# Tokens of a hierarchical MoE sorted by group on the chip and run through their own group's experts, in tiles of 128 slots, with the context's feed-forward placed ahead of it

## The chip, the cores and the metric

The kernel runs on one core of a Trainium2 chip, in one launch. The core's engines work beside each other and are tied by semaphores: TensorE (PE) multiplies, VectorE (DVE) and ScalarE (ACT) work on elements, GpSimd (POOL) does some of that too, and SyncE (SP) starts the transfers that bring weights from HBM. The metric is the device time of one execution in microseconds (us), here the median of the runs.

## The reference, cut to what matters

Two transformer blocks on 256 tokens of width 1024. Block one: three mixers (differential attention, retention, memory attention), merged through `w_o`, layer norm, and a mixture of experts with two levels. Block two, of two layers, modulates with vectors made from `c` and `c_ctx` (`c @ mod_w`, 1024x9216 for each layer), and has half feed-forwards of width 2816, window attention and a Fourier mix. In the first of its layers the 256 context rows take a feed-forward of their own with the weights of the latent one. Context rows do not depend on block one.

```python
# hier_moe: 4 groups of 4 experts
p_top, g_idx = lax.top_k(softmax(t @ w_rg + b_rg), 1)      # one group for a token
sel = take_along_axis(e_logits, g_idx)                       # that group's 4 logits
pe_top, e_idx = lax.top_k(softmax(sel), 2)                   # two experts of the 4
combine = sum(one_hot(g_idx * 4 + e_idx, 16) * w_tok)
for e in range(16):
    h = silu(t @ w1[e]) * (t @ w3[e])          # w1, w3: 1024 x 512, w2: 512 x 1024
    out = out + combine[:, e:e + 1] * (h @ w2[e])

# second block, layer 0
mod_lat = silu(c) @ mod_w[0] + mod_b[0];  mod_ctx = silu(c_ctx) @ mod_w[0] + mod_b[0]
x     = post_norm_update(x,     0.5 * swiglu(modulate(x, mod_lat, 0), ffn_wi, ffn_wo), ...)
ctx_s = post_norm_update(ctx_s, 0.5 * swiglu(modulate(ctx_s, mod_ctx, 0), ffn_wi, ffn_wo), ...)
```

The group of a token is known only at run time; `combine` is zero in all but two of 16 columns.

## The kernel before, in words

All data are f32. A product of matrices is made as three passes in a rounded format (float32r): each operand is split into `hi` and `lo`, and hi·hi, hi·lo and lo·hi are summed in a bank. Weights come in **pieces** of 128x2048 f32 (1 MB), about 340 of them. SP fetches each into one of 4 `raw` slots, ACT rounds it to `hi` (L245), DVE subtracts to get `lo` (L254), 4 slots for each half (`RAW_SLOTS`, `SPLIT_SLOTS`). One piece serves 24 matmuls of 128x512 (L412, L1690, L1717) or 48 of 128x256 (L468).

Each stage of the network is a `Stage` with a generator for each engine; `Program.run` writes the order in which every engine goes through the stages, and nothing else sets it. SP's order is the order of pieces, with other transfers that a stage asks for (`load_later`) sorted in by a key. A stage may be **paced** into another: `Pace` takes one step of it at each of so many ticks.

A `FeedForward` of n chunks takes 256 hidden columns in a chunk: two up pieces (L1690, 48 matmuls), SiLU on ACT (L1735), the product on DVE (L1760, and L1762 where the row's `combine` weight is multiplied in), 4 transposes (L1701), `ht_hi` on ACT (L1740), `ht_lo` on DVE (L1768), and one down piece (L1717, 24 matmuls). The MoE, `moe`, is such a stage with 32 chunks: all 256 tokens pass through all 16 experts. The others, `ctx_ffn`, `x_ffn0`, `x_ffn2`, `x_ffn3` and `x_ffn5`, have 11 chunks. Between two of them stand a residual and layer norm (DVE, L1199, L1201, L1105), the multiplication by gain rows (L1156, L1158), and an `Lhs` stage: the tokens transposed on PE (L322) and split (L343, L346, L374).

A `Modulation` stage fetches `mod_w` in blocks of 512 KB into two slots. DVE multiplies each by the vector's columns and adds (L1525, L1527: 4 instructions of 128x512 a block for one vector, 8 for two). A chunk of 512 columns has four blocks, and matmuls with ones (L1574, L1577) then sum over partitions. Layer 0 has 18 chunks, the first 6 for both vectors.

The order before: memory attention (`k_mem`, `q_mem`, `mem`, `gate2`, `br2`), differential attention, retention, `w_o` and norm, x transposed, `Router`, `moe` with `mod0` (18 chunks) paced in and the context's transposes `ctx_t` in its ending, `ctx_ffn` with 6 chunks of layer 1 (`mod1a`), `x_ffn0` with 6 (`mod1b`), window attention, `x_ffn2` with 6 (`mod1c`), `x_ffn3`, Fourier mix, `x_ffn5`.

Of the kernel before, what the change touches and what calls it, by code (L numbers as in the profile page):

```python
# [8 lines left out]
F32R = mybir.dt.float32r  # L9
ALU = mybir.AluOpType  # L10
# [3 lines left out]
P = 128  # L14
BANK = 512
# [15 lines left out]
N_ROUTE = N_GROUPS + N_EXPERTS  # L31
D_FF_EXPERT = 512
# [11 lines left out]
def constants():  # L44
# [10 lines left out]
    for h in range(RET_HEADS):  # L55
# [19 lines left out]
           "ident": np.eye(P), "index": np.tile(np.arange(N_GROUPS), (P, 1)),  # L75
           "r_fold": np.tile(np.eye(N_GROUPS + N_EXPERTS), (2, 1))}
# [20 lines left out]
class Seat:  # L97
# [3 lines left out]
    def __init__(self, tally, engine):  # L101
        self.tally, self.e = tally, engine
        self.raised, self.seen, self.prev, self.next, self.state, self.own = {}, {}, None, 0, {}, {}

# [26 lines left out]
    def dma(self, dst, src, sem, *names):  # L131
        self.tally.used.add(sem)
        self.e.dma_start(dst, src).then_inc(self.tally.sems.get(sem), 16)
# [53 lines left out]
class Kernel:  # L187
# [91 lines left out]
    def load_weights(self, s):  # L279

        for n, stage, part in sorted(self.loads, key=lambda x: x[0]):
            if stage is None:
                s.wait_ge(("lo", n - RAW_SLOTS))
                slot = n % RAW_SLOTS
                for i, (view, src) in enumerate(self.pieces[n][0]):
                    s.dma(view(self.m["raw"][:, slot, :]), src, f"raw{slot}", ("raw", n))
# [4 lines left out]
class Lhs(Stage):  # L291
# [22 lines left out]
    def pe(self, s):  # L314
        s.wait_ge(("ld", "ident"))
        for t in range(NT):
            for j, use in enumerate(self.use):
                ps = self.k.ps(use[0])
                s.wait_ge(self.ready[t], self.k.empty(use))
                for i in range(2):  # L320
                    kk = 2 * j + i
                    last = s.e.transpose(ps[:, i * SEQ + t * P:i * SEQ + t * P + P],  # L322
                                         self.src[:, t, kk * P:kk * P + P], self.m["ident"][:])
                s.then_inc(last, "pe_turn", (self.name, "turned", j, t))
        s.mark((self.name, "turned"))
        yield

    def act(self, s):
        for j, use in enumerate(self.use):
            ps, (h, l) = self.k.ps(use[0]), self.parts(j)  # L330
            if self.affine is None:
                s.wait_ge((self.name, "turned", j, NT - 1), self.free)
                s.then_inc(s.e.activation(h, ps[:], ACT.Copy), "act_out", (self.name, "hi", j))
                continue
            if j % 2 == 0:
                continue
            scale, shift = self.affine
            s.wait_ge((self.name, "turned", j, NT - 1), *self.affine_ready, *self.scratch_free)
            if j >= 2:
                s.wait_ge((self.name, "lo", j - 2))  # L340
# [2191 lines left out]
```

## Time and profile before

| | before |
|---|---|
| median of 3 runs | 2332.93 us (2330.33 to 2333.35) |
| profiled execution, its time | 2338.05 us |
| its span | 2336.3 us |
| mean granted TensorE clock over it | 0.962 |
| PE busy | 2171.5 us, 93% |
| DVE busy | 1547.7 us, 66% |
| ACT busy | 999.2 us, 43% |
| HBM read | 450 MB, 193 GB/s over the span |

A stage's stretch is read from the chain of waits, between the last matmul or transpose of one stage and that of the next. Within a stretch, the busy time of PE beside its length says whether another engine or a transfer held it. The time of the profiled execution is 1.75 us above its span and 5.1 us above the median of the runs.

### The profile page before, as it was taken

The numbers are of one execution on the slowest core, as the hardware profiler recorded it, in microseconds if no ns is written. First come the engines' busy times: TensorE is split into PE (matmuls) and PEld (weight loads), VectorE is DVE, ScalarE is ACT, GpSimd is POOL, SyncE is SP. The second block draws the span as 40 slices with busy tenths as digits, with TensorE's granted clock in tenths as the row PEclk, the third lists the DMA queues.
The fourth block names the chain that finished last, engine by engine and source line by source line (L and its number), as shares of the span: only waits on it lengthen the run. The fifth ranks groups of instructions, "written<-read, shape, count | busy, mean of one in ns | idle before, by whom it ended". The sixth has DMA issues, their size and how long they took to land.

```text
span 2336.3 us, 25965 instructions
## 1 busy us (share of the span) xinstructions
PE 2171.5 (93%) x10414; PEld 1803.8 (77%) x10414; DVE 1547.7 (66%) x1929; ACT 999.2 (43%) x1187; POOL 93.2 (4%) x118
## 2 busy tenths in 40 slices
PE   6999899889999999999999899868899899978997
PEld 6988688767888888887888788656788688867885
DVE  3354755678888877756776767787767664466454
ACT  3444544443333334445433434446444444344442
POOL 0000000100000000000000000026000000000000
PEclk9999799989999999999999999979999999988998
DMA  7365155547776777764885677420587465524550
GB/s 278 109 210 198 37 180 172 183 146 259 246 250 234 245 257 269 258 213 163 277 277 186 239 265 253 148 69 19 180 275 265 162 199 194 179 86 162 189 189 36
DMA packets 295767, 452.97 MB, mean 194 GB/s; under 512 B 12608, under 2 KB 191040, under 8 KB 295648
## 3 DMA queue, kind: packets, MB, share of 16 engines
q1 hardware_dynamic: 289360, 434.68, 54.5%
q0 software_dynamic: 5600, 14.48, 2.1%
q10 hardware_dynamic: 688, 2.16, 0.2%
q8 instruction: 83, 1.36, 0.2%
q14 instruction: 36, 0.29, 0.0%
HBM read 450.22 MB, written 1.05 MB: 193 GB/s over the span
## 4 chain that ended last, share of the span: by engine, by line
PE 74%; DVE 15%; DMA 4%; ACT 4%; issue 2%; POOL 1%; SPq 0%; ACTq 0%; DVEq 0%
PE bank L1690 33%; PE bank L1717 16%; PE bank L412 12%; PE bank L468 5%; DMA b<-in_mod_w 4%; DVE lo L254 4%; DVE b L1527 2%; PE bank L1701 2%; POOL work L863 1%; DVE bn L1105 1%; PE bank L322 1%; ACT hi L245 1%; DVE xt_lo L374 1%; DVE work L1199 1%; PE bank L1577 1%
## 5 line engine op out<-in xcount | busy, mean ns | idle before, releaser
L254 DVE TENSOR_TENSOR lo<-raw,hi 128x2048 fp32r<-128x2048 f32 x342 | 779.2, 2285 | 367.5 <-ACT hi L245 367.0
L245 ACT ACTIVATE hi<-raw 128x2048 fp32r<-128x2048 f32 x342 | 651.1, 1909 | 367.5 <-PE bank L1717 251.2
L1690 PE MATMUL bank<-hi,xt_hi 128*128 128x512 f32 x1392 | 558.3, 401 | 10.0 <-DVE xt_lo L374 7.2
L1690 PE MATMUL bank<-hi,xt_lo 128*128 128x512 f32 x1392 | 548.1, 394 | 0.0
L1690 PE MATMUL bank<-lo,xt_hi 128*128 128x512 f32 x1392 | 547.9, 394 | 0.0
L1690 PEld LDWEIGHTS bank<-hi,xt_hi 128*128 128x128 f32 x1392 | 265.3, 191 | 64.9 <-issue 9.8
L1690 PEld LDWEIGHTS bank<-hi,xt_lo 128*128 128x128 f32 x1392 | 264.8, 190 | 57.2
L1690 PEld LDWEIGHTS bank<-lo,xt_hi 128*128 128x128 f32 x1392 | 265.2, 191 | 53.4 <-issue 0.5
L1717 PE MATMUL bank<-hi,ht_hi 128*128 128x512 f32 x696 | 222.3, 395 | 6.3 <-DVE ht_lo L1768 6.3
L1717 PE MATMUL bank<-lo,ht_hi 128*128 128x512 f32 x696 | 220.1, 392 | 0.0
L1717 PE MATMUL bank<-hi,ht_lo 128*128 128x512 f32 x696 | 219.4, 391 | 0.0
L1740 ACT ACTIVATE ht_hi<-bank 128x512 fp32r<-128x512 f32 x87 | 52.0, 598 | 347.4 <-PE bank L1701 347.4
L1527 DVE SCALAR_TENSOR_TENSOR b<-b,cvec 128x512 f32<-128x512 f32 x196 | 144.5, 750 | 39.6 <-DMA b<-in_mod_w 35.6
L1735 ACT ACTIVATE b<-bank 128x256 f32<-128x256 f32 x174 | 66.5, 384 | 235.9 <-PE bank L1690 235.9
L1717 PEld LDWEIGHTS bank<-hi,ht_hi 128*128 128x128 f32 x696 | 130.8, 189 | 35.7 <-DVE ht_lo L1768 7.4
L1717 PEld LDWEIGHTS bank<-hi,ht_lo 128*128 128x128 f32 x696 | 131.7, 189 | 27.8
L1717 PEld LDWEIGHTS bank<-lo,ht_hi 128*128 128x128 f32 x696 | 131.5, 189 | 27.4
L1527 DVE SCALAR_TENSOR_TENSOR decay<-b,cvec,decay 128x512 f32<-128x512 f32 x126 | 94.6, 750 | 63.6 <-DMA b<-in_mod_w 61.1
L412 PE MATMUL bank<-hi,xt_hi 128*128 128x512 f32 x320 | 129.3, 404 | 5.9 <-DVE xt_lo L374 3.7
L412 PE MATMUL bank<-lo,xt_hi 128*128 128x512 f32 x320 | 127.5, 399 | 0.0
L412 PE MATMUL bank<-hi,xt_lo 128*128 128x512 f32 x320 | 127.1, 397 | 0.0
L1768 DVE TENSOR_TENSOR ht_lo<-bank,ht_hi 128x512 fp32r<-128x512 f32 x87 | 59.6, 685 | 82.5 <-ACT ht_hi L1740 82.5
(297 smaller groups left out, 2438.4 us busy)
## 6 DMA issues: line engine op xcount, KB each, us to landing
raw<-in_ffn_wi SPq DMA_DIRECT2D x220, 512.0 KB, 4.8
b<-in_mod_w SPq DMA_DIRECT2D x144, 512.0 KB, 5.9
raw<-in_w SPq DMA_DIRECT2D x128, 512.0 KB, 4.4
raw<-in_ffn_wo SPq DMA_DIRECT2D x55, 1024.0 KB, 4.9
raw<-in_w_in SPq DMA_DIRECT2D x40, 1024.0 KB, 5.1
raw<-in_w SPq DMA_DIRECT2D x32, 1024.0 KB, 4.9
raw<-in_w_branch SPq DMA_DIRECT2D x12, 1024.0 KB, 5.0
raw<-in_w_mem_kv SPq DMA_DIRECT2D x8, 1024.0 KB, 7.5
```

What stands on the lines that cost most here:

```text
L245: s.then_inc(s.e.activation(self.m["hi"][:, n % SPLIT_SLOTS, 0:used], self.m["raw"][:, n % RAW_SLOTS, 0:used], ACT.Copy), "act_hi", ("hi", n))
L254: s.then_inc(s.e.tensor_tensor(self.m["lo"][:, n % SPLIT_SLOTS, 0:used], self.m["raw"][:, n % RAW_SLOTS, 0:used], self.m["hi"][:, n % SPLI ...
L322: last = s.e.transpose(ps[:, i * SEQ + t * P:i * SEQ + t * P + P], self.src[:, t, kk * P:kk * P + P], self.m["ident"][:])
L412: last = s.e.matmul(ps[:], a[:, kk, tok], b[:, j, :], start=(kk == 0 and i == 0), stop=(kk == KD - 1 and i == 2))
L468: last = s.e.matmul(out, b[:, kk % KH, cols], a[:, kk, :], start=(kk == 0 and i == 0), stop=(kk == KD - 1 and i == 2))
L1527: ins = s.e.scalar_tensor_tensor(out=out, in0=w, scalar=col, in1=out, op0=ALU.mult, op1=ALU.add)
L1690: last = s.e.matmul(ps[:], a[:, kk, tok], b[:, j, :], start=(kk == 0 and p == 0), stop=(kk == KD - 1 and p == 2))
L1701: last = s.e.transpose(self.k.ps(use[0])[:, j * SEQ + t * P:j * SEQ + t * P + P], self.hidden[:, i % 2, t, j * P:j * P + P], self.m["ident ...
L1717: last = s.e.matmul(self.k.ps(2 * t + half)[:], a[:, j, t * P:t * P + P], w[:, j, half * BANK:(half + 1) * BANK], start=(i == 0 and j == 0 ...
L1735: s.then_inc(s.e.activation(self.gated[:, i % 2, t, :], self.k.ps(self.use[i][t][0])[:, F_CHUNK:], ACT.Silu), "act_out", (self.name, "gate ...
L1740: s.then_inc(s.e.activation(self.m["ht_hi"][:, i % 2, :, :], self.k.ps(self.turns[i][0])[:], ACT.Copy), "act_out", (self.name, "hi", i))
L1768: s.then_inc(s.e.tensor_tensor(self.m["ht_lo"][:, i % 2, :, :], self.k.ps(use[0])[:], hi.bitcast(F32), ALU.subtract), "dve_out", (self.nam ...
```

## The change

**Routing to slots.** `Slots` ranks each token within its group: matmuls of a constant 128x128 matrix ("before": ones above the diagonal) with the one-hot groups count the tokens ahead of it. The group with the most tokens is moved to the last place, where it gets two tiles of 128 slots; each of the other three has at most 128 tokens and gets one. So `N_TILES` is 5. Permutation matrices `perm` (tokens by slots) and `perm_t` (slots by tokens) are made with comparisons and transposes, and `w_slot` holds each slot's four expert weights. The order of the groups is written as integers, which SP reads into registers; weights of an expert are then fetched from an address that a register gives.

**Gather, experts, spread.** `SplitTokens` splits x into `x_hi` and `x_lo`. `Gather` makes the transposed tokens of a tile with matmuls against `perm` (32 a tile, 128 columns each). `Experts` runs 12 experts, those of the first three places, each over one tile: tokens are now the stationary side and weights the moving one, so that every matmul still has 512 columns. One expert takes 6 pieces (4 up, 2 down) with 12 matmuls each, and 4 transposes. After four experts the sum of a tile is split and spread back to tokens by `perm_t`: 8 matmuls, added to x. `LastGroup` is a `FeedForward` of 8 chunks over the two tiles of the last place (256 slots), with the spread (16 matmuls), the residual and the norm at its end.

**Order.** `ctx_t` goes ahead of `w_o` and `ctx_ffn` directly behind it. Into `ctx_ffn` go x's transposes in two halves (`LhsByPairs`, after the first up pieces), the router, `Slots`, `mod0b` and `SplitTokens`, paced, and `gather0` in its ending. Then `experts`, `last`, `gain2`, `x0`, `x_ffn0`.

**Modulation.** `mod0` becomes four stages: `mod0a` (4 chunks, both vectors: 18 steps over the 18 ticks of `k_mem`, `q_mem`, `mem` and `gate2`), `mod0b` (2 chunks) in `ctx_ffn`, `mod0c` (4) in `last`, `mod0d` (8) in `x_ffn0`. Layer 1 becomes `mod1a` (9) in `x_ffn2` and `mod1b` (9) in `x_ffn3`. The key of `load_later` becomes a property of the stage (`lead`), for `mod0a` one piece earlier.

How it stands in the program. In matmuls of 512 columns, L1690 and L1717 had 4176 and 2088; now there are 3024 and 1512, and 576 (L1742) and 288 (L1765) in `Experts`. Transposes of hidden columns go from 348 to 252 and 48. The pieces are as many as before (341).

DVE in the memory heads, one head's softmax rows (st), before:

```order
L254 TENSOR_TENSOR lo<-raw,hi 128x2048 x7
L599 TENSOR_REDUCE st<-bank 128x1
L601 TENSOR_SCALAR st<-st 128x1
L599 TENSOR_REDUCE st<-bank 128x1
L601 TENSOR_SCALAR st<-st 128x1
L613 RECIPROCAL st<-st 128x1
L599 TENSOR_REDUCE st<-bank 128x1
L601 TENSOR_SCALAR st<-st 128x1
```

The same place after; `mg<-spare,cvec,mg` is the multiply-add of `mod0a`, which accumulates in `mg` from a block in `spare`:

```order
L654 TENSOR_REDUCE st<-bank 128x1
L656 TENSOR_SCALAR st<-st 128x1
L668 RECIPROCAL st<-st 128x1
L1939 SCALAR_TENSOR_TENSOR mg<-spare,cvec,mg 128x512 x4
L654 TENSOR_REDUCE st<-bank 128x1
L656 TENSOR_SCALAR st<-st 128x1
L668 RECIPROCAL st<-st 128x1
L1939 SCALAR_TENSOR_TENSOR mg<-spare,cvec,mg 128x512 x4
L654 TENSOR_REDUCE st<-bank 128x1
L656 TENSOR_SCALAR st<-st 128x1
L668 RECIPROCAL st<-st 128x1
L1939 SCALAR_TENSOR_TENSOR mg<-spare,cvec,mg 128x512 x4
L1946 TENSOR_TENSOR mg<-mg,row_c 1x512 x2
```

Between the rows of each head and query tile now stand four multiply-adds, and at a chunk's end the bias and the copy to `mod`.

SP, the fetches of weights at a place within the MoE before:

```order
L133 DMA raw<-in_w 128x2x1024
L133 DMA b<-in_mod_w 128x2x512
L133 DMA raw<-in_w 128x4x256 x2
L133 DMA b<-in_mod_w 128x2x512
L133 DMA raw<-in_w 128x4x256 x2
L133 DMA b<-in_mod_w 128x2x512
L133 DMA raw<-in_w 128x2x1024
L133 DMA b<-in_mod_w 128x2x512
L133 DMA raw<-in_w 128x4x256 x2
L133 DMA b<-in_mod_w 128x2x512
L133 DMA raw<-in_w 128x4x256 x2
```

SP at the start of the MoE after: the loads of the group order, the arithmetic on registers (ISA), and fetches from a register's address:

```order
L139 DMA raw<-in_ffn_wo 128x2x1024 x2
L293 TENSOR_LOAD order
L293 ISA x2
L293 TENSOR_LOAD order
...
L139 ISA
L139 DMA raw<-in_w 128x4x512
L139 ISA
L139 DMA raw<-in_w 128x4x512 x3
L139 ISA
L139 DMA raw<-in_w 128x4x512
...
L139 DMA raw<-in_w 128x2x1024 x2
L139 ISA
L139 DMA raw<-in_w 128x4x512
```

The up pieces are now fetched whole (4 blocks of 512 columns) where they were two fetches of 256 columns each, and no modulation stands between them.

PE at the end of `w_o` (L412) before, with x's transposes (L322) and the router:

```order
L412 MATMUL bank<-lo,yt_hi 128x512
L412 MATMUL bank<-hi,yt_lo 128x512
L322 MATMUL bank<-ident,x 128x128 x16
L1319 MATMUL bank<-xt_hi,r_w 40x256
L1321 MATMUL bank<-xt_lo,r_w 20x256
L1318 MATMUL bank<-xt_lo,r_w 20x256
L1319 MATMUL bank<-xt_hi,r_w 40x256
```

The same place after (L467 is `w_o`, L2107 the first up piece of `ctx_ffn`, L337 the first half of x's transposes):

```order
L467 MATMUL bank<-lo,yt_hi 128x512
L467 MATMUL bank<-hi,yt_lo 128x512
L2107 MATMUL bank<-hi,xt_hi 128x512
L2107 MATMUL bank<-lo,xt_hi 128x512
...
L2107 MATMUL bank<-lo,xt_hi 128x512
L2107 MATMUL bank<-hi,xt_lo 128x512
L337 MATMUL bank<-ident,x 128x128 x8
L2107 MATMUL bank<-hi,xt_hi 128x512
L2107 MATMUL bank<-lo,xt_hi 128x512
```

24 matmuls of `ctx_ffn` now stand between the last matmul of `w_o` and the first transpose of the normed x.

The diff, its core:

```diff
+class Slots(Stage):            # planned: ranks, permutations, order of the groups
...
+            for k in range(N_TILES):
+                s.then_inc(s.e.tensor_scalar(self.m["perm"][:, t, k * P:k * P + P], self.m["count"][:], float(k * P), slot,
+                                           ALU.add, ALU.is_equal), "dve_out", (self.name, "placed", t))
...
+class Gather(Stage):
...
+            for j in range(KH):
+                kk = q * KH + j
+                for t in range(NT):
+                    last = s.e.matmul(self.k.ps(use[0])[:, j * P:j * P + P], x[:, t, kk * P:kk * P + P],
+                                      self.m["perm"][:, t, self.tile * P:self.tile * P + P], start=(t == 0),
+                                      stop=(t == NT - 1))
...
+class Experts(Stage):
...
+                for q, n in enumerate(self.n_up[i, part]):
+                    wh, wl = self.k.halves(n, KH)
+                    s.wait_ge(self.lhs.tile(g, q), ("hi", n), ("lo", n))
...
+                        for p, (a, b) in enumerate(((hi, wh), (hi, wl), (lo, wh))):
+                            last = s.e.matmul(ps, a[:, kk, cols], b[:, j, :], start=(kk == 0 and p == 0),
+                                              stop=(kk == KD - 1 and p == 2))
...
+            elif what == "spread":
+                for t in range(NT):
...
+                    for h, y in enumerate(self.y):
+                        last = s.e.matmul(self.k.ps(use[0]), self.m["perm_t"][:, i, t * P:t * P + P],
+                                          y[:, part * BANK:(part + 1) * BANK], start=(h == 0), stop=(h == 1))
...
     def load_later(self, stage, i):
-        self.loads.append((len(self.pieces) + RAW_SLOTS + SPLIT_SLOTS - 1.5, stage, i))
+        self.loads.append((len(self.pieces) + stage.lead, stage, i))
...
+    def expert(self, s, name, place, e):
+        return self.k.d[name][0][bass.ds(s.groups[place] * PER_GROUP + e, 1)].rearrange("e (k p) n -> p (e k) n", p=P)
...
-        go(self.begin, self.mem_t, self.v_mem, self.x_t, self.k_mem, self.q_mem, self.mem, self.gate2, self.yt2,
-           self.br2)
+        go(self.begin, self.mem_t, self.v_mem, self.turn_rows, self.x_t)
+        pace = Pace(chain(self.mod0a), self.mod0a.steps(), 18)
+        for _ in chain(self.k_mem, self.q_mem, self.mem, self.gate2):
+            pace.tick()
+        pace.rest()
+        go(self.yt2, self.br2)
...
-        go(self.rows_ln1, self.turn_rows, self.router_weights, self.merged_t, self.w_o, self.x1, self.gain1)
+        go(self.rows_ln1, self.load_context, self.router_weights, self.merged_t, self.ctx_t, self.w_o)
...
-        pace = Pace(chain(self.mod0, self.load_context), self.mod0.steps() + 1, 3 * self.moe.n - 12)
-        for what in steps(self.moe):
+        pace = Pace(routing(), self.mod0b.steps() + 6, 3 * self.ctx_ffn.n - 6)
+        for what in steps(self.ctx_ffn):
             if what == "early":
-                for _ in router:
+                next(x1, None)
+            elif what == "second":
+                for _ in x1:
                     pass
+                go(self.gain1, self.rows_ln2)
...
+                go(self.gathers[0])
...
+        for what, i, part in steps(self.experts):
+            if what == "gather":
+                go(self.gathers[i])
+            else:
+                next(last)
+        pace = Pace(chain(self.mod0c), self.mod0c.steps(), 3 * self.last.n - 3)
...
+        go(self.gain2, self.x0)
...
-        paced(self.x_ffn0, chain(self.mod1b), self.mod1b.steps(), ending=[self.fold_ctx, self.ctx1])
+        paced(self.x_ffn0, chain(self.mod0d), self.mod0d.steps(), ending=[self.fold_ctx, self.ctx1])
...
-        paced(self.x_ffn2, chain(self.mod1c), self.mod1c.steps())
+        paced(self.x_ffn2, chain(self.mod1a), self.mod1a.steps())
...
-        go(self.rows_10, self.x_ffn3, self.fold_4, self.x4, self.gain_4, self.fourier, self.rows_11)
+        paced(self.x_ffn3, chain(self.mod1b), self.mod1b.steps())
```

## Rows read from the trace of the kernel before

**Rows 1.** The page: busy us of the engines, share of the span, instructions.

```profile
PE 2171.5 (93%) x10414; PEld 1803.8 (77%) x10414; DVE 1547.7 (66%) x1929; ACT 999.2 (43%) x1187; POOL 93.2 (4%) x118
```

**Rows 2.** Windows by stage: start:end us, length, each engine's busy us, clock, DMA share, GB/s.

```profile
48.01:94.09 46.08, 46.06 (x384) 45.86 (x383) 18.26 (x11) 18.23 (x17) 0.00 (x0) 1.00 0.48 172
94.09:111.82 17.73, 16.36 (x81) 13.78 (x82) 5.28 (x24) 10.29 (x32) 0.00 (x0) 1.00 0.01 4
474.31:490.83 16.52, 7.24 (x33) 5.78 (x33) 12.06 (x24) 8.47 (x16) 0.00 (x0) 0.71 0.20 64
490.83:1064.80 573.97, 566.09 (x2586) 466.86 (x2587) 440.67 (x531) 225.67 (x206) 11.57 (x23) 0.99 0.70 242
1064.80:1266.32 201.52, 196.92 (x903) 163.39 (x901) 143.54 (x155) 84.94 (x82) 4.03 (x8) 0.97 0.73 245
1266.32:1467.26 200.94, 193.78 (x903) 161.18 (x901) 141.09 (x155) 84.94 (x82) 3.05 (x6) 0.98 0.69 234
1664.14:1849.05 184.91, 184.74 (x822) 150.51 (x823) 130.34 (x126) 80.00 (x76) 3.97 (x8) 1.00 0.74 250
1867.92:2049.95 182.03, 182.03 (x810) 150.38 (x811) 96.22 (x73) 77.55 (x71) 1.09 (x2) 0.98 0.57 188
```

**Rows 3.** The chain of waits within x_ffn3: start us, us, what.

```profile
1887.80 5.49 PE bank L1690 x24
...
1898.73 5.44 PE bank L1690 x24
1904.61 5.47 PE bank L1690 x24
```

**Rows 4.** Groups by line and shape: busy us, mean ns, idle us before them.

```profile
L254 DVE TENSOR_TENSOR lo<-raw,hi 128x2048 fp32r<-128x2048 f32 x341 | 778.0, 2288 | 367.2 <-ACT hi L245 366.8
L245 ACT ACTIVATE hi<-raw 128x2048 fp32r<-128x2048 f32 x341 | 650.1, 1912 | 367.5 <-PE bank L1717 251.2 <-PE bank L412 109.6 <-PE bank L1690 6.0
...
L1527 DVE SCALAR_TENSOR_TENSOR b<-b,cvec 128x512 f32<-128x512 f32 x196 | 144.5, 750 | 39.6 <-DMA b<-in_mod_w 35.6
...
L1527 DVE SCALAR_TENSOR_TENSOR decay<-b,cvec,decay 128x512 f32<-128x512 f32 x126 | 94.6, 750 | 63.6 <-DMA b<-in_mod_w 61.1
...
L1768 DVE TENSOR_TENSOR ht_lo<-bank,ht_hi 128x512 fp32r<-128x512 f32 x87 | 59.6, 685 | 82.5 <-ACT ht_hi L1740 82.5
```

**Rows 5.** Windows of 20 us with the most bytes, columns as in the first windows.

```profile
0.00:20.00 20.00, 3.65 (x16) 3.28 (x16) 3.65 (x7) 6.16 (x7) 4.32 (x11) 1.00 0.93 342
1200.00:1220.00 20.00, 20.00 (x95) 16.64 (x94) 13.43 (x16) 8.78 (x8) 1.58 (x3) 1.00 0.95 311
```

**Rows 6.** DMA issues of the page: KB each, median us from issue to landing.

```profile
b<-in_mod_w SPq DMA_DIRECT2D x144, 512.0 KB, 5.9
...
raw<-in_w SPq DMA_DIRECT2D x32, 1024.0 KB, 4.9
...
raw<-in_w_o SPq DMA_DIRECT2D x4, 1024.0 KB, 7.9
```

**Rows 7.** Timeline of DVE in the memory heads: start us, us, instruction.

```profile
101.32 0.42 DVE L599 TENSOR_REDUCE st<-bank 128x1 f32<-128x256 f32 x1 [2.06 <-ACT b L627]
...
103.28 0.42 DVE L599 TENSOR_REDUCE st<-bank 128x1 f32<-128x256 f32 x1 [1.27 <-ACT b L627]
```

**Rows 8.** Chain of waits from ctx_ffn's end into x_ffn0.

```profile
1266.32 0.45 PE bank L1701 x4
...
1290.56 1.81 ACT hi L245
...
1294.60 0.17 DVE lo L254
...
1297.70 1.09 PE bank L1701 x4
```

**Rows 9.** Timeline of PE at ctx_ffn's end, clock at its lower level.

```profile
1260.30 1.05 PE L1717 MATMUL bank<-hi,ht_lo 128*128 128x512 f32 x2
...
1262.00 1.05 PE L1717 MATMUL bank<-lo,ht_hi 128*128 128x512 f32 x2
```

More of the change, by code:

```diff
@@ L316, in pe @@
         for t in range(NT):
[L317 to L324, printed above, removed]
+            for j in range(KD // 2):
+                self.turn(s, t, j)
@@ L1773, in dve, with dve_tail @@
                 yield what
+        self.dve_tail(s)
+        self.residual.norm.last(s)
+        s.mark((self.name, "dve"))
+    def dve_tail(self, s):
         for t in range(NT):
@@ new lines, in __init__ @@
+        self.router = Router(k, "router", self.x1, "router_weights")
+        self.slots = Slots(k, "slots", "router", [("ret", "dve"), ("ret", "pe")])
+        self.split_x = SplitTokens(k, "split_x", x, [("gain1", t) for t in range(NT)],
+                                   [("br1", "dve"), ("mod0b", "dve"), ("router", "logits")])
+        xt_free = [[("ctx_ffn", "up")]] * 2 + [[("experts", "up", n, 1)] for n in (3, 7, 11)]
+        self.gathers = [Gather(k, f"gather{i}", i, i % 2, "split_x", "slots", xt_free[i]) for i in range(N_TILES)]
@@ new lines, in __init__ @@
+        gathered = Gathered(k, self.gathers)
+        split = [("split_x", w, t) for w in ("hi", "lo") for t in range(NT)]
+        self.experts = Experts(k, "experts", gathered, x, split, (self.expert_up, self.expert_down), [("ctx_ffn", "pe")],
+                               "slots")
+        second = Residual(k, "res2", x, [("experts", "x")], 1.0, norm_before=centred(res_ctx.norm))
+        self.mod0c = Modulation(k, "mod0c", 0, range(6, 10), m["b2"][:], m["b4"][:], [("gather4", "pe"), ("mod0b", "pe")])
@@ L2380, in run, with routing @@
+        def routing():
+            for _ in router:
+                yield
+            next(slots)
+            yield
+            for _ in range(4):
+                next(mod0b)
+                yield
+            next(slots, None)
+            yield
+            yield from mod0b
+            yield from steps(self.split_x)
+        pace = Pace(routing(), self.mod0b.steps() + 6, 3 * self.ctx_ffn.n - 6)
+        for what in steps(self.ctx_ffn):
             if what == "early":
-                for _ in router:
-                    pass
+                next(x1, None)
+            elif what == "second":
+                for _ in x1:
+                    pass
+                go(self.gain1, self.rows_ln2)
+            elif what == "tick":
+                pace.tick()
@@ L2387, in run @@
                 pace.tick()
-        warm(ACT.Silu)
-        paced(self.ctx_ffn, chain(self.gain2, self.mod1a), self.mod1a.steps() + 1, ending=[self.x0])
+            elif what == "ending":
+                pace.rest()
+        go(self.gain2, self.x0)
         warm(ACT.Silu)
         go(self.rows_00)
-        paced(self.x_ffn0, chain(self.mod1b), self.mod1b.steps(), ending=[self.fold_ctx, self.ctx1])
+        paced(self.x_ffn0, chain(self.mod0d), self.mod0d.steps(), ending=[self.fold_ctx, self.ctx1])
```

714 lines of the change are left out of this document (570 added, 144 removed).

## The prediction

> **What bounds the kernel now.** I read the page first, then the chain of waits to cut the span into stages, then the windows of those stages, then groups and single rows. PE is busy for 2171.5 of 2336.3 us [rows 1]: it is the bound, and a stage costs what its matmuls cost plus what holds them up. In the MoE PE is busy 566.09 of 573.97 us, while DVE has 440.67, ACT 225.67, and the DMA share is 0.70 [rows 2]. A clean chunk, 72 matmuls of 512 columns and 4 transposes, takes 16.81 us (1887.80 to 1904.61), and 24 matmuls take 5.44, so 0.2267 each [rows 3]; 72 of them are 16.3, which leaves 0.5 for the transposes. The MoE is 32 such chunks (538 us), modulation's sums, the router and a boundary. DVE's main load is one `lo` of 2.288 us a piece, against 5.44 us of matmuls; ACT's is 1.912 [rows 4]. So weights arrive at 1 MB per 5.6 us, and neither DMA nor DVE is near its limit in a feed-forward.
>
> A boundary between two feed-forwards is not free: from the last transposes of `ctx_ffn` (1266.32) to the first of `x_ffn0` (1297.70) there are 31.4 us [rows 8], in which 72 matmuls and 16 transposes (18.4 us) can stand. So about 13 us are lost to the norm on DVE, which delays the `lo` of the next pieces. At the end of `w_o` it is worse: of 16.52 us PE works 7.24, at a mean clock of 0.71 [rows 2].
>
> The sum is made against the profiled execution, 2338.05 us, of which 1.75 lie around its span; it stands 5.1 us above the median.
>
> **Experts.** 32 chunks become 12 experts over 128 slots and 8 chunks over 256. An expert has 72 matmuls of 512 columns as a chunk has, so 864 matmuls are gone: 196 us at 0.2267. Added: 5 gathers of 32 matmuls with 128 columns. No row has such a matmul; 384 of 256 columns take 46.08 us, 0.12 each [rows 2], and 512 columns take 0.2267, so 128 would take 0.067 on the line through both, and at most 0.2267: 2.1 to 7.3 us a gather. I take 4.5 (nearer the lower end, plus waits for banks); four of them lie here, 18 us. The spreads of three groups are 24 matmuls of 512 columns, 5.4. PE then has 12 x 16.9 + 18 + 5.4 = 226 us.
>
> DVE: 6 x 2.288 = 13.7 an expert, `ht_lo` and the product at 0.685 each, and per group six spread or split instructions and two gather copies at about that (1.4 an expert): 16.5 us an expert, 198 in all, just under PE. The pieces are the third bound, and here the change asks for more: 72 pieces of 1.0486 MB in 226 us is 334 GB/s, where the MoE has run at 242 [rows 2]. The fullest windows moved 342 GB/s at a share of 0.93 and 311 at 0.95 [rows 5]. So the pieces take 221 us at 342 GB/s, 205 if that share rose to 1.00, and 243 at 311. Three bounds within 15% of each other do not overlap perfectly; I take 236, with 222 and 268 as the ends (the upper one is worked out below). The norm of `ctx_ffn` gives one boundary of 13 us: 249. `last` has 8 chunks of 16.8 with sums and waits of `mod0c`, 17.9 as in a stage of that load, 143. Together 392 against 574: **-182 us**.
>
> On transfers, the Trainium skill (DMA: Bandwidth & Descriptors, Measured) gives 341 GB/s for 1 MB transfers and more for larger ones, and its fit (Anatomy of one DMA) has 2.0 us fixed and the rest at 436 GB/s. The trace agrees with the first figure (342) and shows nothing of the second; by the second, with transfers overlapping, the pieces would take 173 us and not matter at all.
>
> **w_o to the end of ctx_ffn.** Before: 16.5 + 201.5 = 218 [rows 2]. After: no norm stands ahead of `ctx_ffn`'s first matmuls, so 11 x 16.81 = 185, x's transposes with their wait 4, sums of `mod0b` 1.5 and waits on it 3, router 2.5, the matmuls and transposes of `Slots` 3, `gather0` 4.5. DVE gets a chain of some 17 us of small instructions for routing and slots, in order with the `lo` it owes; DVE has 143.54 of 201.52 us busy there before [rows 2], so most of it is covered and I charge 8. Sum 211.5: **-6.5**. Without that cover it would be +2.5.
>
> **Memory attention.** `k_mem` and `q_mem` have room: DVE is busy 18.26 of 46.08 us [rows 2]. `mem` has not: it lasts 17.73 us at cycles of 1.96 us (101.32 to 103.28) [rows 7], DVE in line between `at`'s scores and its weights. About 9 of the 18 steps fall there, each a block for two vectors: 4 instructions of 0.750 [rows 4] at every second or third softmax row, about 3 us, and with a fetch of 5.9 us in two slots [rows 6] each block can't come faster than every 3 us. So a cycle of 2 becomes 4 to 5 for 9 steps: +25 us. Below, if half of it hides under softmax, +12; above, with each block waited for, +35. Reading the context before `w_o` puts `ctx_t`'s transposes and splits into the open, **+3**. Together **+28**.
>
> **x_ffn0.** Before, 200.94 [rows 2]: 185 of chunks, 3 of sums, 13 of boundary. After, `last` ends with y's split, 16 spread matmuls, the residual, the norm, `gain2`, then `x0`'s transposes and splits, and only then can a piece be multiplied. From the end of `w_o` to the MoE it was 16.5 with a router of 2.5 in it: 14, plus 3 for split and spread, plus 4 for the gain: 21. With 185, sums and waits of 34 paced steps (6.4) and 3 of idle clock this is 215: **+14**.
>
> **x_ffn2, x_ffn3.** 6 chunks of modulation before in `x_ffn2`, 9 after: DVE goes from 130.34 of 184.91 to about 150. `x_ffn3` had none (96.22 of 182.03 [rows 2]) and gets 9. DVE waited 35.6 + 61.1 us for blocks of `mod_w` before [rows 4], and DVE's waiting delays `lo`. In `x_ffn2` 36 fetches at 5.9 us are 212 us of landing in two slots. I take **+10** and **+16**; the low ends are +3 and +6 (the waits fall where DVE is idle), the high ones +20 each.
>
> **Sum.** -182 - 6.5 + 28 + 14 + 10 + 16 = -120.5, so 2217.5 by the profiled execution, 2212 by the median.
>
> **Rivals.**
>
> *The moved modulation hides and the pieces keep up* (0.20). For it: the low ends above are all within the rows; against it, DVE waits on `mod_w` today. -10 in the experts, -13 in `mem`, -7 and -10 in the last two: 40 less, 2172.
>
> *Slots of pieces bind the experts* (0.20). A `raw` slot is taken from issue until its `lo` is done: at the landing of 7.9 us that `w_o`'s pieces had [rows 6], 1.9 and 2.3 for the halves and 1.5 to issue, 13.6 us for a slot, 3.4 for a piece with four slots. 72 pieces are 245 us; with gathers and spreads in series 268, 32 more: 2244. Against it: 4.9 us was the landing of other 1 MB pieces [rows 6], which gives 2.7 a piece, covered.
>
> *PE falls to its lower clock in the experts* (0.04, the other side). 12 matmuls come per piece, half of what a piece gives now, so each late piece leaves a gap, and with gaps PE may be granted 1.2 GHz. The rows at that level show 4 matmuls in 1.70 us (1260.30 to 1262.00) [rows 9], 0.425 each, behind a wait for `DVE b`; 72 are 30.6, an expert 31.7, 380 + 23 = 403 instead of 236: 2379. It decides once an expert takes 27.7 us: 236 + 120 = 356, less 23, over 12. Against it, the mean clock is 0.97 to 1.00 in every feed-forward [rows 2], boundaries included. The Trainium skill (TensorE: Matmul & The Clock Gate, HAM oscillation) warns of this for products with 128 rows, whose engine waits for transfers between short bursts, and would give about this time; the trace has no stage with bursts so short.
>
> *No effect* (0.01): the experts save nothing since something else bound the MoE. PE's 566 of 574 us speaks against it.
>
> The forecast itself has 0.55.
>
> **How the numbers follow.** Likeliest: 2212. The low rival and the slots' rival are at 2172 and 2244, each with some spread, so 2170 to 2258 holds the main case and most of both; what is left out is the lower clock, mishaps of several kinds above 2258, and gains below 2170. About 0.2% (4.7 us) is what a measurement of this kernel can tell from no change. Faster 0.95, same 0.01, slower 0.04.
>
> **What would show it.** In the profile after: an expert of 19 to 20 us, with PE's idle time ended by `DVE lo` and behind it the fetch; 17.9 for a chunk of `last`; 40 to 45 us from `q_mem`'s last matmul to `gate2`'s first; no gap at `w_o`'s end; some 21 us without matmuls between `last` and `x_ffn0`; `x_ffn3` at 198. I am wrong if the experts run at their 16.9 us (too high by 10 or more), if PE shows its lower clock there, or if routing on DVE holds `ctx_ffn` far beyond 8 us.

## The result, and the profile after

The changed kernel takes 2308.05 us, median of four runs (2307.11 to 2309.3), against 2332.39 (2330.33 to 2333.35): a ratio of 0.9897, with an interval of 0.988 to 0.9914. It is faster by 24 us where 120 had been forecast: clear of the noise, and outside the range of 2170 to 2258. The profiled execution took 2309.3 us, its span is 2307.5.

The page of the changed kernel, the rows that answer to [rows 1] and [rows 6]:

```profile
PE 2057.1 (89%) x9742; PEld 1699.0 (74%) x9742; DVE 1551.0 (67%) x1938; ACT 997.9 (43%) x1164; POOL 94.5 (4%) x120
...
raw<-in_w SPq DMA_DIRECT2D x80, 1024.0 KB, 6.6
b<-in_mod_w SPq DMA_DIRECT2D x128, 512.0 KB, 6.0
```

PE lost 114 us of busy time and DVE none, and the span is only 29 us shorter. PE now stands idle for longer (250 us of the span instead of 165), and the mean granted clock is 0.936 instead of 0.962. To see where, I read both chains of waits and cut them at the last transposes of each stage. The times are those of the spans.

| stretch | before | after | difference | forecast |
|---|---|---|---|---|
| start to the end of `w_o` | 474.3 | 502.7 | +28.4 | +28 |
| to the end of `ctx_ffn`, first gather in it | 218.0 | 204.5 | -13.5 | -6.5 |
| MoE (experts and last group) | 574.0 | 422.1 | -151.9 | -182 |
| `x_ffn0` | 200.9 | 228.4 | +27.5 | +14 |
| attention and `x_ffn2` | 381.8 | 419.2 | +37.4 | +10 |
| `x_ffn3` | 200.9 | 245.2 | +44.3 | +16 |
| rest | 286.5 | 285.5 | -1.0 | 0 |

Windows of the changed kernel; the columns are those of [rows 2]:

```profile
94.40:111.80 17.40, 10.41 (x45) 7.95 (x44) 15.95 (x32) 2.62 (x8) 0.49 (x1) 0.72 0.56 168
...
738.85:755.70 16.85, 16.85 (x78) 13.91 (x77) 14.70 (x9) 12.49 (x8) 0.00 (x0) 1.00 0.97 347
755.70:782.87 27.17, 25.49 (x110) 21.70 (x109) 16.74 (x11) 13.68 (x10) 0.00 (x0) 0.81 0.71 260
...
1129.27:1174.01 44.74, 32.11 (x134) 25.68 (x133) 29.38 (x40) 20.42 (x27) 2.07 (x4) 0.85 0.29 94
...
1129.63:1358.08 228.45, 205.60 (x911) 166.20 (x910) 156.33 (x175) 89.33 (x90) 5.57 (x11) 0.96 0.66 226
...
1776.85:2022.02 245.17, 213.55 (x903) 171.29 (x902) 162.27 (x191) 86.20 (x85) 5.48 (x11) 0.91 0.64 221
```

The first row is the memory heads: in 17.4 us DVE is busy 15.95 and PE 10.41, where PE had 16.36 of 17.73 [rows 2]. The second is an expert without a gather or a spread beside it: PE is busy all of its 16.85 us at the full clock, with the DMA engines at a share of 0.97 and 347 GB/s. The third is an expert with a gather, 10.3 us longer, at a clock of 0.81. The fourth is the serial part from the last transposes of the last group to the first of `x_ffn0`, and the fifth is `x_ffn0` as a whole. The last is `x_ffn3`: PE is idle 31.6 us of 245.2, and at the clock of 0.91 its busy time is 213.55 us, where it is 202.22 in a run at 0.96 that is shown below.

The kernel before, from the last transposes of `ctx_ffn` to the first of `x_ffn0`:

```profile
1266.16:1297.70 31.54, 24.38 (x118) 20.05 (x116) 22.53 (x36) 17.90 (x23) 0.00 (x0) 0.94 0.17 50
```

So 13.2 of the 27.5 us that `x_ffn0` has gained stand in this serial part.

What DVE waited for in the changed kernel (us, times, longest):

```profile
DVE decay L1939 <- DMA b<-in_mod_w: 103.5, 39, 4.9
DVE spare L1939 <- DMA b<-in_mod_w: 38.6, 18, 4.3
DVE decay L1937 <- DMA b<-in_mod_w: 34.2, 10, 10.0
DVE spare L1937 <- DMA b<-in_mod_w: 16.1, 5, 7.1
```

With two smaller rows (5.2 and 3.8) this is 201 us; in the kernel before, the two rows of L1527 [rows 4] and two smaller ones (14.3) are 111. The chain of waits in `x_ffn3` after shows what hangs on it (start us, us, what):

```profile
1907.76 0.10 DVE decay L1946
...
1908.37 0.67 DVE ht_lo L2193
1909.04 2.20 DVE lo L260
1911.24 0.44 DVE b L2185 x2
1911.67 7.13 DMA b<-in_mod_w
...
1918.83 0.76 DVE decay L1939
...
1920.28 2.30 DVE lo L260
1922.60 0.37 SPq L139
...
1923.56 6.64 DMA b<-in_mod_w
```

The loop closes on itself: DVE finishes an instruction, only then is the next block of `mod_w` issued, it lands 6.6 to 7.1 us later, DVE multiplies, makes the `lo` that frees a `raw` slot, SP issues a piece and behind it the next block. There is no matmul in the loop; PE follows it. The DMA share of 0.64 in this stage says that the engines are not full. The reading is that the block is late because it was asked for late; the third slot below tests it.

### The profile page after: what moved, and what is told of

The parts are those of the page before. It is cut to its first block, busy times and chain, and to the rows that moved or that the text cites. A ratio compares the mean times of both kernels' runs of the same rounds, so it can differ in the third digit from the quotient of the medians.

```text
span 2307.5 us, 24742 instructions
## 1 busy us (share of the span) xinstructions
PE 2057.1 (89%) x9742; PEld 1699.0 (74%) x9742; DVE 1551.0 (67%) x1938; ACT 997.9 (43%) x1164; POOL 94.5 (4%) x120
## 4 chain that ended last, share of the span: by engine, by line
PE 54%; DVE 20%; DMA 14%; ACT 5%; issue 4%; POOL 1%; SPq 1%; DVEq 0%; ACTq 0%
PE bank L2107 16%; PE bank L467 12%; DMA b<-in_mod_w 12%; PE bank L2134 10%; DVE lo L260 7%; PE bank L1742 3%; PE bank L523 3%; PE bank L1765 2%; ACT hi L251 2%; DVE decay L1939 2%; DMA raw<-in_w 1%; POOL work L918 1%; PE bank L337 1%; DVE mg L1939 1%; PE bank L1644 1%
## 5 line engine op out<-in xcount | busy, mean ns | idle before, releaser
L2107 PE MATMUL bank<-hi,xt_hi 128*128 128x512 f32 x1008 | 403.5, 400 | 9.7 <-DVE xt_lo L396 9.7
L2107 PE MATMUL bank<-hi,xt_lo 128*128 128x512 f32 x1008 | 397.0, 394 | 0.0
L2107 PE MATMUL bank<-lo,xt_hi 128*128 128x512 f32 x1008 | 396.2, 393 | 0.0
L2134 PE MATMUL bank<-hi,ht_hi 128*128 128x512 f32 x504 | 176.4, 425 | 59.9 <-DVE ht_lo L2193 59.9
L2107 PEld LDWEIGHTS bank<-hi,xt_hi 128*128 128x128 f32 x1008 | 191.9, 190 | 49.7 <-issue 11.4
L2107 PEld LDWEIGHTS bank<-hi,xt_lo 128*128 128x128 f32 x1008 | 191.4, 190 | 41.6
L2107 PEld LDWEIGHTS bank<-lo,xt_hi 128*128 128x128 f32 x1008 | 191.9, 190 | 38.9 <-issue 0.2
L2134 PE MATMUL bank<-lo,ht_hi 128*128 128x512 f32 x504 | 170.2, 413 | 0.0
L2134 PE MATMUL bank<-hi,ht_lo 128*128 128x512 f32 x504 | 169.2, 411 | 0.0
L467 PE MATMUL bank<-hi,xt_hi 128*128 128x512 f32 x320 | 129.3, 404 | 6.0 <-DVE xt_lo L396 3.7
L467 PE MATMUL bank<-lo,xt_hi 128*128 128x512 f32 x320 | 127.4, 398 | 0.0
L467 PE MATMUL bank<-hi,xt_lo 128*128 128x512 f32 x320 | 126.9, 397 | 0.0
L1939 DVE SCALAR_TENSOR_TENSOR spare<-b,cvec,spare 128x512 f32<-128x512 f32 x84 | 62.5, 751 | 40.3 <-DMA b<-in_mod_w 38.6
L1742 PE MATMUL bank<-hi,xt_hi 128*128 128x512 f32 x192 | 77.2, 402 | 12.2 <-DVE lo L260 6.6
```

The costliest lines, as they stand in the source:

```text
L467: last = s.e.matmul(ps[:], a[:, kk, tok], b[:, j, :], start=(kk == 0 and i == 0), stop=(kk == KD - 1 and i == 2))
L1742: last = s.e.matmul(ps, a[:, kk, cols], b[:, j, :], start=(kk == 0 and p == 0), stop=(kk == KD - 1 and p == 2))
L1939: ins = s.e.scalar_tensor_tensor(out=out, in0=w, scalar=col, in1=out, op0=ALU.mult, op1=ALU.add)
L2107: last = s.e.matmul(ps[:], a[:, kk, tok], b[:, j, :], start=(kk == 0 and p == 0), stop=(kk == KD - 1 and p == 2))
L2134: last = s.e.matmul(self.k.ps(2 * t + half)[:], a[:, j, t * P:t * P + P], w[:, j, half * BANK:(half + 1) * BANK], start=(i == 0 and j == 0 ...
```

## The experiments

Stretches are named by their lengths as in the table. The expert stretch is from the last transposes of `ctx_ffn` to the first of the last group: 294.5 us in the changed kernel. In kernels that leave it alone it was 287.5 to 294.5, so a few us there mean nothing. The runs up to the two halves at the front are one execution each, and those of the last three have four or five; the kernel before, beside them, took 2330 to 2338 us, so differences below some 8 us between single runs are not told apart by the total.

**No fetches for the modulation.** This takes the wait away and leaves DVE's work.

```diff
+        if i >= 2:
+            return
-        s.wait_ge((self.name, "raw", i), "cvec", ...)
+        s.wait_ge((self.name, "raw", i % 2), "cvec", ...)
```

> All four stages of modulation fetch only their first two blocks of mod_w; VectorE multiplies the same two blocks again and again, so its work is unchanged and the vectors come out other than the reference's. Theory A (VectorE waits in its queue for blocks that two slots and a landing of 6 to 9 us bring too late): x_ffn2 falls from 228 to about 190, x_ffn3 from 245 to about 190, x_ffn0 from 228 to about 210, the memory heads lose half of their 28 us; in all 2308 becomes 2180 to 2220. Rival B (VectorE's added multiplications themselves hold the pieces): x_ffn2 and x_ffn3 stay above 215, in all above 2265.

Measured: 2223.1 us, 85 less. `x_ffn3` falls from 245.2 to 215.1, attention and `x_ffn2` from 419.2 to 388.4, `x_ffn0` from 228.4 to 219.4. The memory heads gave back 4 us of 28 only. So the total is 3 us above the range of theory A and 42 below the bound of rival B, and B falls as the bulk. Stage by stage A was too high: `x_ffn3` stays at 215, the bound that B had named, where A had said 190. What stays in the feed-forwards is about 14, 7 and 19 us, and the heads are another case. The last group falls too, from 131.5 to 125.0 us between its first and last transposes. The window from the first work of the heads to `gate2` in this run:

```profile
94.40:136.30 41.90, 33.05 (x143) 27.52 (x143) 33.03 (x74) 10.06 (x32) 0.49 (x1) 0.76 0.00 1
```

Nothing is fetched (a share of 0.00), DVE is busy for 33.03 us, and the stretch that took 17.7 [rows 2] takes 41.9.

**A third slot.** The same two theories against a third, that blocks and pieces compete for the rate.

```diff
-        self.slots = ring.rearrange("p (s k n) -> p s k n", s=2, k=2)
+        two = ring.rearrange("p (s k n) -> p s k n", s=2, k=2)
+        self.slots = [two[:, 0], two[:, 1]] + ([k.m["at"][:]] if name in ("mod0d", "mod1a", "mod1b") else [])
...
-        s.wait_ge((self.name, "read", i - 2), *(self.free if i < 2 else []))
+        s.wait_ge((self.name, "read", i - self.n_slots), *(self.free if i < self.n_slots else []))
```

> A third slot of 512 KB (in the buffer of the attention weights, free there) for the blocks of mod0d, mod1a and mod1b; nothing else. Theory A (round trip of a block against two slots): x_ffn2 and x_ffn3 fall by 15 to 30 us each, x_ffn0 by 5 to 15, in all 2240 to 2275. Rival C (the blocks compete with the pieces for the DMA engines' rate, whatever the slots): within 8 us of 2308. Rival B (VectorE's work): within 8 us as well.

Measured: 2236.5 us, 72 less. `x_ffn0` 217.1, attention and `x_ffn2` 390.5, `x_ffn3` 215.3. Its window of `x_ffn3`, and the largest of DVE's waits for a block in all of the run:

```profile
1732.72:1948.06 215.34, 202.22 (x902) 164.85 (x902) 164.15 (x189) 86.20 (x85) 5.46 (x11) 0.96 0.73 252
```

```profile
DVE decay L1940 <- DMA b<-in_mod_w: 19.0, 5, 9.2
```

All bytes are fetched, at 252 GB/s instead of 221, and `x_ffn3` is as long as in the run that fetched nothing (215.1). So the whole cost of the fetches there was their round trip against two slots, and neither the rate nor the bytes. DVE's waits for blocks fall from 201 to 45 us. Rival C is out, and so is B as the main cause.

**Half the bytes of the experts.** Each of the 72 pieces is fetched by half, so the result of the experts is another.

```diff
-[self.k.piece([(whole(BANK), self.up(i, part, q))]) for q in range(2)]
+[self.k.piece([(lambda r: whole(BANK)(r)[:, 0:2, :], lambda r, f=self.up(i, part, q): f(r)[:, 0:2, :])]) for q in range(2)]
```

> The 72 pieces of the 12 experts are fetched by half (512 KB each, the other half of the slot keeps older data, so the experts' result is another); all matmuls, halves and products stay. Theory D (pieces at the DMA limit have no reserve, and each gather, spread and boundary costs a late piece and a slower clock behind it): a clean expert stays at 16.9 us, the stretch from ctx_ffn's last transposes to the first of the last group falls from 294 to about 265. Rival E (the gathers themselves and VectorE's waits for them cost it): it stays above 287.

Measured: 2304.3 us, and an expert stretch of 287.1. With 187 GB/s a clean expert takes 16.84 us as before. The stretch is at the low end of those that nothing had changed. Theory D had said 265 and falls: full DMA engines are not what makes the gathers dear.

**A gather's copies on ScalarE.**

```diff
-        for i in (0, 2):
+        for i in range(4):
             self.take(s, i, lambda out, ps: s.e.activation(out, ps, ACT.Copy), "act_out")
...
-        for i in (1, 3):
-            self.take(s, i, s.e.tensor_copy, "dve_out")
```

> The two copies of a gather that VectorE made (xt_lo) go to ScalarE, so that VectorE never waits for a gather's matmuls. Theory D: the stretch of the experts stays at 294 within 5. Rival E (VectorE in line behind the gather delays the lo of the next pieces): it falls by 10 to 20, in all to 2290 or so.

Measured: 2295.3 us, expert stretch 284.7. That is 10 below the changed kernel, but 3 below the lowest of its like: a small gain at best. With both theories short, I read the chain of waits of the changed kernel around a gather:

```profile
752.18 7.12 DMA raw<-in_w
...
759.32 1.93 ACT hi L251
...
761.28 2.29 DVE lo L260
763.57 0.67 DVE b L1816
...
764.29 5.30 PE bank L1644 x24
769.59 7.97 PE bank L1765 x24
```

The gather's second bank is one that the product on DVE (L1816) frees, and that product stands in line behind the `lo` of a later piece. After it, 24 matmuls take 7.97 us where they take 5.44 at the full clock [rows 3]. The timeline of PE shows the same place:

```profile
761.60 1.00 PE L1644 MATMUL bank<-perm,x_hi 128*128 128x128 f32 x8
764.29 1.89 PE L1644 MATMUL bank<-perm,x_lo 128*128 128x128 f32 x8 [1.68 <-DVE b L1816]
765.98 1.91 PE L1644 MATMUL bank<-perm,x_hi 128*128 128x128 f32 x8
```

Behind 1.68 us of idle time the same 8 matmuls take 1.9 us instead of 1.0. This gave theory H and the later run that moves the gather.

**Memory heads free of modulation.**

```diff
-        pace = Pace(chain(self.mod0a), self.mod0a.steps(), 18)
-        for _ in chain(self.k_mem, self.q_mem, self.mem, self.gate2):
+        pace = Pace(chain(self.mod0a), self.mod0a.steps(), 12)
+        for _ in chain(self.k_mem, self.q_mem):
             pace.tick()
+        go(self.mem)
+        for _ in chain(self.gate2):
+            pace.tick()
```

> The 18 steps of mod0a are paced over the 12 ticks of k_mem, q_mem and gate2; none stands in the memory heads. Theory F (after the run without fetches, which took only 4 of the 28 us back there: VectorE's multiplications in line with the softmax are the price): w_o's last matmul moves from 502.3 to 485 to 492 (the rest stays, since VectorE then has 54 us of work in the 46 us of k_mem and q_mem), in all 2292 to 2300. Rival G (the work costs the same wherever it stands, since VectorE's sum over this front part decides): 500 or later, in all within 4 us of 2308.

Measured: 2314.2 us, `w_o` ends at 502.3. Theory F missed. The chain of waits at the front is made of blocks on the way (24.3% of the stretch from 48 to 165 us) and multiplications (18.7%): steps taken from the heads made `k_mem` and `q_mem` wait for fetches instead.

**Late gathers.**

```diff
-                if n % PER_GROUP == 1 and part == 1:
-                    yield "gather", n // PER_GROUP + 1, 0
...
             yield "down", n, 0
+            if n % PER_GROUP == 1:
+                yield "gather", n // PER_GROUP + 1, 0
+            if n == self.n - 2:
+                yield "gather", N_TILES - 1, 0
```

> Gathers 1 to 4 move from behind the next expert's second up pieces to behind the down pieces of their expert, 24 matmuls later; the same instructions otherwise. Theory H (a gather waits for the bank that the product on VectorE frees, behind two lo, and the idle time lowers PE's clock for what follows): each of the four is cheaper by 2 to 4 us, the stretch from ctx_ffn to the last group falls from 294 to 280 to 286, in all 2294 to 2300. Rival E (VectorE's wait for the gather's matmuls delays the next lo): no change within 3 us.

Measured: 2289.8 us, expert stretch 273.6. The timeline of PE and the window of the same expert, which took 27.17 us before the edit:

```profile
765.53 1.00 PE L1644 MATMUL bank<-perm,x_hi 128*128 128x128 f32 x8
766.37 1.06 PE L1644 MATMUL bank<-perm,x_lo 128*128 128x128 f32 x8
767.26 1.06 PE L1644 MATMUL bank<-perm,x_hi 128*128 128x128 f32 x8
768.15 1.06 PE L1644 MATMUL bank<-perm,x_lo 128*128 128x128 f32 x8
769.05 0.45 PE L1742 MATMUL bank<-hi,xt_hi 128*128 128x512 f32 x1
```

```profile
754.13:774.56 20.43, 20.43 (x109) 17.49 (x108) 16.52 (x11) 13.72 (x10) 0.00 (x0) 1.00 1.01 353
```

The gather is now its 32 matmuls, 3.5 us, with no idle time, and the clock stays at 1.00 though the DMA engines are full. Theory H stands, and its size was too low (273.6 where 280 to 286 had been expected): it was the wait for the bank, and the lower clock behind it. The three last runs have this edit too, and their stretch is 273.7 to 273.8.

**Both edits on the gathers.**

> Both edits on the gathers together: behind the down pieces, and all four copies on ScalarE. If theory H and rival E each hold a part, the stretch of the experts is 272 to 280, in all 2285 to 2292; if they are two names for one wait, it is that of the better one alone, 284.

Measured: 2296.4 us, expert stretch 277.3. The two don't add up: the stretch is 3.7 us longer than with the late place alone, which the later runs use. The two totals are single runs, 6.6 us apart, and say nothing by themselves.

**Layer 1 spread over three feed-forwards**, 8, 8 and 2 chunks, two slots.

```diff
-Modulation(k, "mod1a", 1, range(9), ...)          Modulation(k, "mod1b", 1, range(9, 18), ...)
+Modulation(k, "mod1a", 1, range(8), ...)          Modulation(k, "mod1b", 1, range(8, 16), ...)
+        self.mod1c = Modulation(k, "mod1c", 1, range(16, 18), ...)
...
+        paced(self.x_ffn5, chain(self.mod1c), self.mod1c.steps())
```

> Layer 1's 18 chunks in 8, 8 and 2 (x_ffn2, x_ffn3, x_ffn5) in place of 9 and 9, two slots as before: 34 steps in 30 ticks where there were 38. Theory A (a tick with two steps needs a block that is fetched only when the slot before it is read): the doubled ticks fall from 8 to 4 in a stage, x_ffn2 and x_ffn3 fall by 8 to 14 us each, x_ffn5 rises by 3 to 6, in all 2285 to 2296. Rival C (the blocks cost by their bytes): the gain is 2/18 of the excess over before, 5 us for each, and x_ffn5 gives them back: within 4 us of 2308.

Measured: 2269.9 us, 38 less, more than theory A had said. Attention and `x_ffn2` 399.2 (20 less), `x_ffn3` 228.0 (17 less), the rest behind it 4 more. One chunk of nine takes away some 60 to 70% of what the third slot had taken away in these two stages (20 of 29 us, 17 of 30). The price is not proportional to the blocks, as rival C would have it. That it lies in the ticks that hold two of them, which fall from 8 to 4 in a stage, fits this and was not measured tick by tick: DVE's waits for blocks fell less than the time did, from 201 to 172 us in all.

**Modulation of layer 0 in two halves at the front.**

```diff
+        pace = Pace(chain(self.mod0a), self.mod0a.steps(), 8)     # chunks 0 and 1
+        for _ in chain(self.k_mem, self.q_mem):
+            pace.tick()
...
+        pace = Pace(chain(self.mod0e), self.mod0e.steps(), 12)    # chunks 2 and 3
+        for _ in chain(self.q_da, self.k_da, self.v_da):
+            pace.tick()
```

> mod0a is cut in two: chunks 0 and 1 over the 8 ticks of k_mem and q_mem, chunks 2 and 3 over the 12 ticks of q_da, k_da and v_da; memory heads and gate2 have none. The same work and the same two slots. Theory G2 (VectorE is overfull where 18 steps of 3 us stand beside 12 pieces and the softmax in some 85 us; it is the density that costs, so the heads alone can't help but a longer stretch can): w_o's last matmul moves from 502 to 478 to 488, in all 2285 to 2296. Rival (each block costs its wait or its 1.6 us on the path wherever it stands): 497 or later, within 6 us of 2308.

Measured: 2302.8 us, `w_o` ends at 498.2. The heads are free now (`gate2` starts at 119.3 where it was 140.1 and, before, 111.8), but 18.6 us are lost again up to the end of the differential attention's projections (134.3 us from the first matmul of `gate2` to the last of `v_da`, where it was 115.6). The chain of waits from 165 to 245 us, by line:

```profile
by line: DMA spare<-in_mod_w 39.0%; DVE lo L260 22.6%; DVE b L1939 17.1%; issue 5.5%; PE bank L1989 4.5%; PE bank L467 3.1%; ACT hi L251 2.4%; DVE b L1946 1.9%; DVE b L1937 1.6%; SPq L139 1.4%; DVE mg L961 0.9%; DVE lam L993 0.4%; DVE work 
```

It is the loop of `x_ffn3` again, at two slots: the 32 sums of the second half (L1989) take 13.8 us on PE, within `v_da`. That asked for the last run.

**Three slots, spread and late gathers together; the same with the front in two halves; and that with more slots for the front** (a third for its first half, a third and fourth for its second, in buffers of gain rows).

> Three slots, layer 1's chunks as 8, 8 and 2, and the late gathers together. If the waits are of different places they add up: 72 from the slots, 20 from the gathers, and 0 to 6 more from the spread (it cured the same waits as the slots, so it can't add its 38): 2210 to 2220. If the slots' and the spread's gains were of different kinds they would add up too, and the time would be 2175 to 2190.

> The same with mod0a cut in two as well. By theory G2 12 to 22 us below the run of the three edits, 2190 to 2205; by its rival within 6 us of it.

> The run of all edits with more slots for the front part too: a third for mod0a (the buffer of a gain row, unused there) and a third and fourth for its second half. Theory A at a new place (in the stretch of q_da, k_da and v_da the chain of waits shows blocks of mod_w as 39%): that stretch loses 10 to 15 of its 17 us, w_o's last matmul moves from 500 to 486 to 491, in all 2206 to 2213. Rival G (VectorE's work is the price there, as the run without fetches said for the memory heads): 497 or later, within 4 us of 2221.5.

Measured: 2222.0 us (ratio 0.9522, 0.9506 to 0.9538), 2221.5 (0.9529, 0.9513 to 0.9545) and **2202.2** (0.9438, 0.9424 to 0.9452).

In the first, attention and `x_ffn2` take 387.1 and `x_ffn3` 217.5, so with a third slot the spread adds nothing, as expected of two cures for one wait; it is 2 us above the range that I had given. The second is no faster than the first: its theory failed. The third moves the end of `w_o` to 480.6, 5 us further than expected. The chain of waits at its front:

```profile
47.02 45.65 PE bank L523 x384
92.68 3.46 PE bank L1995 x32
96.14 5.25 PE bank L647 x16
```

`k_mem` and `q_mem` are one unbroken run of 384 matmuls, with their modulation beside them, and `q_da` and `k_da` stay one (46.06 us, as in the changed kernel). The gain lies mostly behind them, where the 32 sums take 3.6 us instead of 13.8. Of the 28.4 us at the front 6.3 are left. Theory A holds at this second place, and rival G is out there.

## Why the prediction was wrong

**The step that failed** is the one on `x_ffn2` and `x_ffn3`, and with them `x_ffn0`: "+10" and "+16", with "the high ones +20 each". It took the added load as DVE's work with some waits, and the three came to +109. Of the 92 us between the forecast for the profiled execution (2217.5) and its time (2309.3), 69 stand here, 30 in the experts, and -7 in `ctx_ffn`. The runs split the 109. With a third slot 11 + 29 + 30 = 70 us go away, and 16 + 9 + 14 = 39 stay, where the prediction had 14 + 10 + 16 = 40 for all. So the wait on the round trip was left out, and what is left has the forecast size. Luck is in that agreement: the 40 held waits too, and in `x_ffn0` 13 of the 16 us are the serial part ahead of its first transposes (44.7 us with two slots, with three and without fetches, 31.5 before), for which the prediction had 8 more, 21 instead of 13. The prediction had the pieces in hand, the landing of 5.9 us and two slots, and the program has 38 steps of modulation for 30 ticks in each of the two stages; it even named "212 us of landing in two slots" as if it fitted. What it didn't ask is when a block may be asked for. A slot is free only when DVE has read the block in it, and SP comes to the fetch behind the pieces of that tick. At under one step a tick, as before, the next tick's 5.6 us cover most of that; a tick with two steps has no cover for the second, and DVE, which works in order, holds the next `lo` meanwhile. This order of events is read from the chain of waits shown above; the third slot and the spread bear it out. The price then falls on PE twice, as idle time and as the lower clock behind it (0.91 in `x_ffn3`, 0.96 with three slots).

**Memory attention, +28**, came out at +28.4, in part by luck and by another share of causes. The heads came to 28 instead of 25, and the +3 for `ctx_t` to nothing: from the first matmul of `gate2` to the end of `w_o` it was 362.8 us before and 363.0 after. The prediction put the fetch rate and DVE's work side by side. In the changed kernel the heads were bound by DVE in line, since without any fetch 24 us stayed; 9 blocks of 3 us stand there, as the prediction had it (a block takes 2 instructions for one vector and 4 for two, half of what the description of the kernel before says). Elsewhere at the front the two slots bind, which only the last run showed, since steps that leave the heads fall into that wait.

**Experts, -182**, were -151.9. The core of it was right: an expert takes 16.85 us, PE's own time, with 347 GB/s beside it; three bounds close to each other did not add anything, and the 10 us that I had put on for that were wrong, as were the 19 to 20 us for an expert. Wrong on the other side were the small parts. The four gathers cost 34 us instead of 18 (10.3, 5.3, 10.1 and 8.5), the spreads 22 instead of 5, the last of them 12 by itself, where DVE's `y_lo` (L1833) is waited for 7.7 us; the last group and the boundary ahead of the experts together 7 more. In the last group, two slots were left in every run, and 6.5 us went away with its fetches; its four chunks of modulation are for both vectors, since the first 10 chunks of layer 0 are, and not the first 6. That the gathers' excess was a wait for a bank, with the lower clock behind it, is borne out by the late gathers; of the spreads no run was made, and their waits are only read from the trace.

**w_o to ctx_ffn, -6.5**, was -13.5. Without the 8 us charged for the routing on DVE the prediction's terms are 203.5 us, and the stretch took 204.5: the routing seems to be covered wholly, not to the half. No run took it away.

**The rivals.** The low one had the modulation hidden and the pieces keeping up: its second half came true, its first was the opposite of what happened. The slots of pieces did not bind the experts: a clean expert took 16.85 us where that rival had 3.4 us for each of 6 pieces, 20.4. That PE's clock would fall in the experts was given 0.04 as a whole, and in a clean expert it did not fall; it fell behind gaps, in stretches of some us. The Trainium skill (TensorE: Matmul & The Clock Gate, HAM oscillation) speaks of gaps by waiting for transfers between bursts; in the trace the gap that lowered the clock at the gather came from a bank that DVE had to free, while a clean expert at a DMA share of 0.97 kept 1.00. The Trainium skill (DMA: Bandwidth & Descriptors, Measured) has 341 GB/s for a transfer of 1 MB, there issued by GpSimd; the trace agrees roughly: issued by SyncE one behind the other, the pieces of an expert came at 347 and, with the late gather, 353 GB/s.

**What stays open.** Between kernels with the same expert part its stretch differed by up to 7 us, without a cause that I could name. Of the 39 us that stay in the feed-forwards with three slots 13 are the serial part ahead of `x_ffn0`; the other 26 were not divided between DVE's line, the sums on PE and the waits for blocks that are left.

## What to carry to other kernels

Before work with fetches of its own is spread over other stages, write down for one block: when its slot is read free, what stands ahead of its fetch in the queue, how long it lands, and when it is wanted. If the pace puts two blocks where one round trip fits, expect the second to be waited for, and with it everything that stands behind it in that engine's order; one more slot was worth 72 us here, three times what the whole change had brought. Small parts between big ones (a gather, a spread) cost what they wait for (here a bank and the split `y_lo`), so place them where that has long been ready; for the gathers a run showed it.

## What the runs showed of the hardware

- A matmul of 128 columns against `perm` took 0.11 us (32 in 3.5 us, at a clock of 1.00, with the late gather), nearly the 0.12 of one with 256 columns [rows 2] and half of the 0.2267 of 512. The line through the two longer ones, which gave 0.067, does not hold below 256. In both cases the weight loads beside them were busy without a break (3.52 of 3.52 us, and 45.86 of 46.08 [rows 2]); that they set the time of the short ones is likely, and no run separates it.
- Behind a gather that waited 1.7 us for a bank in its midst, 24 matmuls of 512 columns took 7.97 us, against 5.44; with the gather moved and no wait, the clock granted over the same expert was 1.00 instead of 0.81.
- 1 MB pieces with rows of 2 or 4 KB kept coming at 353 GB/s at a DMA share of 1.01 for 20 us, with PE busy throughout (the window of the late gather).
